# Buffers, banks and norm rows of a full decoder layer rearranged

### Which function is being tuned?

```python
h = layer_norm(x)
z = h @ w_in                      # u, q, three k/v pairs, gates
y_ssm = s5(u)                     # diagonal state-space scan, GLU, projection
y_nsa = sparse_attention(q, ...)  # compressed, selected and window branches
h = layer_norm(ALPHA * h + (gate_ssm * y_ssm + gate_nsa * y_nsa) @ w_out)
h = layer_norm(ALPHA * h + cross_attention(h, mem))
h = layer_norm(ALPHA * h + (silu(h @ w_gate) * (h @ w_up)) @ w_ffn_out)
```

### What was edited?

Slots 100, 128 and 132 are given out after the last k tile, 148, 168 and 176 earlier than before or newly; 16 and 20 are taken out between the v tiles and xv, since VA and memR lie there now; 152 comes later and 104 goes. The compression moves go from SyncE's queue to ScalarE's. The state-space inputs are turned by 16 transposes of two groups each, where 128 products with half an identity stood, and the copies of the result go in four parts; the state matrices are turned after the third k tile. The products for wo, xo and fout go to two banks by column halves, and the residual with its moments is taken by halves. The scale and shift rows are split into rounded high and low rows, stacked (44 partitions), and spread by one rounded product each. The memory turns and the filler products stand elsewhere around the first norm.

```diff
-FIRST_SLOTS, S5_IN_SLOTS, S5_SLOTS, EVERY = range(-16, 28, 4), (88, 92, 197.25), (108, *range(152, 168, 4)), len(TILES)
-STATES_IN = used("q", 7) + 0.5
+FIRST_SLOTS, S5_IN_SLOTS, O_SLOTS, S5_SLOTS, EVERY = range(-16, 28, 4), (88, 92, 197.25), (100, 128, 132), (108, *range(156, 168, 4)), len(TILES)
+STATES_BUILT, STATES_IN, BLOCKS_SCORED, HALF_SCORED = (used(*_tile) + 0.5 for _tile in (("k", 3), ("q", 7), ("gmn", 7), ("sso", 3)))
 PLACES = [
-    (0, EVERY, (*FIRST_SLOTS[0:4], *FIRST_SLOTS[6:])),
+    (0, EVERY, (*FIRST_SLOTS[0:4], *FIRST_SLOTS[6:8], *FIRST_SLOTS[10:])),
     (0, used("wo", 7), FIRST_SLOTS[4:6]),
+    (0, used("v", 3), FIRST_SLOTS[8:10]),
+    (STATES_BUILT, EVERY, O_SLOTS[1:]),
+    (STATES_BUILT, used("xo", 7), O_SLOTS[:1]),
     (STATES_IN, EVERY, (197.25,)),
     (STATES_IN, used("gmn", 7), (88, 92)),
     *((used("v", b), EVERY, (48 + 4 * b, 64 + 4 * b)) for b in range(4)),
@@ -99,16 +102,17 @@
     (used("w1", 0), used("gmn", 7), (116,)),
     (used("w2", 0), EVERY, (120, 124)),
     (used("gmn", 7), EVERY, (36,)),
+    (BLOCKS_SCORED, used("xo", 7), (148,)),
     (used("sso", 3), EVERY, (193,)),
     (used("sso", 3), used("xq", 7), (184, 188)),
-    (used("nsa", 4), EVERY, (136, *range(168, 184, 4))),
+    (HALF_SCORED, EVERY, (168, 176)),
+    (used("nsa", 4), EVERY, (136, 152, 172, 180)),
     (used("nsa", 7), EVERY, (140,)),
     (used("wo", 4), EVERY, (32,)),
-    (used("xq", 3), EVERY, (104,)),
-    (used("xv", 0), EVERY, (*FIRST_SLOTS[4:6], 128, 132)),
+    (used("xv", 0), EVERY, (*FIRST_SLOTS[4:6], *FIRST_SLOTS[8:10])),
     (used("xv", 7), EVERY, (112, 116, 184, 188))]
 
-SAME_COUNT = {104: 88, 172: 92}
+SAME_COUNT = {172: 92}
...
-    _free = sorted(f for f in _free if f[1] > _c)
+    _free = sorted((f for f in _free if f[1] > _c), key=lambda f: (f[0], f[0] and f[1], f[2]))
...
-LN_BANKS = (1, 1, 2, 1)
+LN_BANKS = (1, 1, 5, 2)
 SCORE_BANKS, TURN_BANKS, PV_BANKS = (1, 5, 0), (2, 3, 7), (6, 4)
 
-NSA_OUT, WO_OUT, XQ_OUT, XV_OUT, XO_OUT = (0, 5), 6, (0, 5), (0, 5), 1
+NSA_OUT, WO_OUT, XQ_OUT, XV_OUT, XO_OUT, FOUT_OUT = (0, 5), (6, 4), (0, 5), (0, 5), (1, 2), (0, 1)
 ROW_TURN = ((3, 7), (2, 4), (3, 7), (3, 7), (4, 6))
 XK_OUT, TH_TURN, XS_OUT, XP_TURN, OH_OUT, OH_TURN = (1, 2, 4, 6), (0, 5, 3, 7), (1, 2), (4, 6), (0, 5, 3, 7), (1, 2, 4, 6)
-SPREAD = (3, 7)
+SPREAD, MEM_TURN = (3, 7), (5, 6, 5, 6)
...
-            def s5_and_compression_moves():
-
-                sp_.wait_ge(kvc_ready, 4)
-                sp_.wait_ge(wst_ready, 8)
-                for zz in range(2):
-                    for e in range(2):
-                        src = kvcT[64 * e:64 * e + 64, 2 * zz:2 * zz + 2, :]
-                        dst = Xc[0][:, zz, e:NKV:2, :, :].rearrange("p h i n -> p h (i n)")
-                        for odd in range(2):
-                            sp_.dma_start(dst[64 * odd:64 * odd + 64], src[:, :, 256 * odd:256 * odd + 256]).then_inc(xc_landed, 16)
+            def output_rows():
...
+                if SLOTS[r] in O_SLOTS and FREED_BY[c] == used("k", 3):
+                    sp_.wait_ge(o_ready, 1)
+                elif SLOTS[r] == 148 and FREED_BY[c] == used("gmn", 7):
+                    sp_.wait_ge(cmp_done, 2)
+                elif SLOTS[r] in (168, 176) and FREED_BY[c] == used("sso", 3):
+                    sp_.wait_ge(score_done, 8)
+                elif SLOTS[r] in S5_IN_SLOTS and FREED_BY[c] == used("q", 7):
...
-                if t == 1:
-                    for j in range(4):
+                if t >= 1:
+                    for j in ((), (0,), (1, 2), (3,))[t]:
                         act.wait_ge(s5_turned, UT_TURNED + j + 1)
-                        copy(UT[:, 8 * j:8 * j + 8, :], bank[2 + j][:, :].rearrange("p (g n) -> p g n", g=8)).then_inc(
-                            ut_ready, 1)
+                        for q in range(2):
+                            for half in range(2):
+                                last = copy(UT[64 * half:64 * half + 64, 8 * j + q:8 * j + 8:2, :],
+                                            bank[2 + j][64 * q:64 * q + 64, :].rearrange("p (g n h) -> p h g n", g=4, h=2)[:, half])
+                        last.then_inc(ut_ready, 1)
             for t in range(4):
                 split(t + 10)
                 act.wait_ge(w_used, used("k", t))
                 copy(kT[:, t, :], bank[t % 2][:, :]).then_inc(k_ready, 1)
                 if t == 1:
                     copy(gate_ssm[:, :], bank[6][:, :]).then_inc(mix_gates_ready, 1)
-            for j in range(8):
-                act.wait_ge(s5_turned, WST_TURNED + j + 1)
-                copy(Wst[:, j // 4, 4 * (j % 4):4 * (j % 4) + 4, :], bank[2 + j % 4][:, :].rearrange(
-                    "p (g n) -> p g n", g=4)).then_inc(wst_ready, 1)
+                elif t == 2:
+                    for j in range(8):
+                        act.wait_ge(s5_turned, WST_TURNED + j + 1)
+                        copy(Wst[:, j // 4, 4 * (j % 4):4 * (j % 4) + 4, :], bank[2 + j % 4][:, :].rearrange(
+                            "p (g n) -> p g n", g=4)).then_inc(wst_ready, 1)
...
+            act.wait_ge(kvc_ready, 4)
+            act.wait_ge(wst_ready, 8)
+            for zz in range(2):
+                for e in range(2):
+                    src = kvcT[64 * e:64 * e + 64, 2 * zz:2 * zz + 2, :]
+                    dst = Xc[0][:, zz, e:NKV:2, :, :].rearrange("p h i n -> p h (i n)")
+                    for odd in range(2):
+                        act.dma_start(dst[64 * odd:64 * odd + 64], src[:, :, 256 * odd:256 * odd + 256]).then_inc(xc_landed, 16)
...
+            act.wait_ge(rows_landed[1], 32)
+            act.wait_ge(hres_ready, 2)
+            copy(sel_r[:, :], row_sel[:, :]).then_inc(rows_ready, 1)
+            copy(rows_hi_lo[:, :], late_rows[:, :]).then_inc(rows_ready, 1)
+            deviation(1)
             memory_copy(0)
+            turned_half(2, 0)
             memory_copy(1)
-            deviation(1)
             memory_copy(2)
+            turned_half(2, 1)
             memory_copy(3)
-            turned_rows(2)
             turned_rows(3)
...
-            lo(13)
...
-            def residual(b, n):
-
-                link(dve.scalar_tensor_tensor(out=hres[:, :], in0=hres[:, :], scalar=ALPHA, in1=bank[b][:, :], op0=ALU.mult,
-                                              op1=ALU.add))
-                moments_of(hres[:, :])
+            def residual(b, n, halves_of, whole):
+
+                for half in range(2):
+                    c = slice(256 * half, 256 * half + 256)
+                    if half == 0:
+                        dve.wait_ge(half_done, halves_of)
+                    else:
+                        dve.wait_ge(w_used, whole)
+                    link(dve.scalar_tensor_tensor(out=hres[:, c], in0=hres[:, c], scalar=ALPHA, in1=bank[b[half]][:, 0:256],
+                                                  op0=ALU.mult, op1=ALU.add))
+                    last = dve.bn_stats(bnst[:, 0, half, :], hres[:, c])
+                link(last)
+                dve.bn_aggr(lmv[:, :], bnst[:, 0, :, :]).then_inc(ln_local, 1)
                 layer_norm(n, hres[:, :])
...
+            dve.wait_ge(rows_ready, 2)
+            tt(rows_hi_lo[32:44, :], late_rows[32:44, :], rows_hi_lo[32:44, :].bitcast(F32), ALU.subtract).then_inc(rows_ready, 1)
+            residual(WO_OUT, 1, 2, used("wo", 7))
...
+                    if a == 0 and k == 2:
+                        for _ in range(2):
+                            mm(bank[7][:, 0:256], cold[:, 0:P], cold[:, 0:256], True, True)
...
-                        for g in range(8 * j, 8 * j + 8):
-                            for half in range(2):
-                                last = mm(bank[2 + j][64 * half:64 * half + 64, NCH * (g % 8):NCH * (g % 8) + NCH],
-                                          U1[:, g, :, :].rearrange("p r c -> p (r c)"), ident[:, half:P:2], True, True)
+                        for i in range(4):
+                            g = 8 * j + 2 * i
+                            last = pe.transpose(bank[2 + j][:, P * i:P * i + P],
+                                                U1[:, g:g + 2, :, :].rearrange("p g r c -> p (g r c)"), ident)
                         last.then_inc(s5_turned, 1)
+            def states_in():
+
+                pe.wait_ge(s5_in_ready, 2)
+                pe.wait_ge(ut_ready, 4)
+                for j in range(8):
+                    if j >= 4:
+                        pe.wait_ge(wst_ready, j - 3)
+                    for e in range(4):
+                        last = pe.transpose(bank[2 + j % 4][:, P * e:P * e + P],
+                                            Pw[:, j // 4, 4 * (j % 4) + e].rearrange("p j c -> p (j c)"), ident)
+                    last.then_inc(s5_turned, 1)
+                pe.wait_ge(mix_gates_ready, 1)
+                for gp in range(NGP):
+                    for ri in range(2):
+                        last = mm(bank[6][32 * (gp % 4):32 * (gp % 4) + 32, P * (gp // 4):P * (gp // 4) + P],
```

(156 more changed lines are left out.)

3 lines of the change are left out of this document (1 added, 2 removed).

### What does the profiler show before the change?

One profiled execution on the slowest core, in us unless ns is written; L12 is line 12 of the kernel. 1 busy time (PEld: TensorE's weight loads), 2 busy tenths in 40 slices (PEclk: granted clock), 3 DMA queues, 4 the chain that ended last, 5 costly groups with the idle time before them and its releaser, 6 DMA issues.

```text
span 351.8 us, 5564 instructions; the slowest of 8 cores (348.7 to 351.8 us)
## 1 busy us (share of the span) xinstructions
PE 337.7 (96%) x2261; PEld 210.2 (60%) x2261; DVE 171.2 (49%) x411; ACT 116.5 (33%) x217; POOL 26.1 (7%) x28
## 2 busy tenths in 40 slices
PE   7798999999999999999999999999999999999964
PEld 3586878665679885997568863646544433343311
DVE  3796699389790999563576732212410400000004
ACT  2948722122127113554387911204122020110200
POOL 3720000000000000000054400000000000000000
PEclk9899999999999999999999999899999999999997
DMA  7995466567884999999999999999999999999950
GB/s 200 327 307 188 110 193 178 164 198 225 229 259 123 243 251 348 328 339 334 319 319 339 334 282 306 331 337 333 336 311 324 343 325 328 315 341 335 341 181 30
DMA packets 28714, 96.36 MB, mean 274 GB/s; under 512 B 3256, under 2 KB 4920, under 8 KB 28560
## 3 DMA queue, kind: packets, MB, share of 16 engines
q1 hardware_dynamic: 28064, 93.97, 84.2%
q10 hardware_dynamic: 624, 2.03, 1.8%
HBM read 93.76 MB, written 0.26 MB: 267 GB/s over the span
## 4 chain that ended last, share of the span: by engine, by line
PE 83%; DMA 7%; DVE 5%; ACT 2%; issue 1%; SPq 0%; POOL 0%
PE bank L1112 76%; DMA slot<-w_fout 6%; PE bank L1140 5%; DMA slot<-w_u 2%; PE bank L1277 1%; PE bank L1161 1%; ACT hF L416 1%; DVE wlo L673 1%; PE bank L1514 1%; DVE bnst L679 1%; ACT hHi L391 1%; DVE Tc L673 0%; DVE hF L703 0%; DVE Sr L977 0%; DVE hLo L673 0%
## 5 line engine op out<-in xcount | busy, mean ns | idle before, releaser
L1112 PE MATMUL bank<-slot,aT 128*64 128x512 f32 (+2 forms) x352 | 68.3, 538 | 0.0
L1112 PEld LDWEIGHTS bank<-slot,aT 128*64 128x64 f32 x352 | 24.1, 137 | 36.3 <-issue 33.3
L399 ACT ACTIVATE whi<-slot 128x1024 fp32r<-128x1024 f32 x16 | 16.9, 1055 | 47.9 <-PE bank L1112 46.7
L1112 PE MATMUL bank<-hHi,whi 128*128 128x512 f32 x64 | 25.7, 401 | 0.0
L1112 PE MATMUL bank<-hLo,whi 128*128 128x512 f32 x64 | 25.0, 391 | 0.0
L1112 PE MATMUL bank<-hHi,wlo 128*128 128x512 f32 x64 | 25.0, 390 | 0.0
L1112 PE MATMUL bank<-whi,hHi 128*128 128x512 f32 x64 | 21.7, 403 | 3.1 <-ACT hHi L391 2.2
L1112 PE MATMUL bank<-slot,hown 128*64 128x512 f32 (+1 forms) x128 | 23.9, 506 | 0.0
L660 POOL TENSOR_SCALAR Sr<-Sr,winv,gates 128x512 f32<-128x512 f32 x16 | 12.4, 774 | 153.9 <-DVE winv L984 153.7
L1112 PE MATMUL bank<-slot,sT 128*64 128x512 f32 x88 | 20.6, 600 | 3.2 <-DMA slot<-w_fout 3.2
L673 DVE TENSOR_TENSOR wlo<-slot,whi 128x1024 fp32r<-128x1024 f32 x13 | 17.2, 1323 | 9.2 <-ACT whi L399 9.1
(11 more groups left out here) (253 smaller groups left out, 554.9 us busy)
## 6 DMA issues: line engine op xcount, KB each, us to landing
slot<-w_fin SPq DMA_DIRECT2D x32, 512.0 KB, 18.6
slot<-w_fout SPq DMA_DIRECT2D x22, 512.0 KB, 18.7
slot<-w_finb SPq DMA_DIRECT2D x16, 384.0 KB, 17.6
slot<-w_gms SPq DMA_DIRECT2D x8, 512.0 KB, 12.7
slot<-w_q SPq DMA_DIRECT2D x8, 512.0 KB, 6.7
slot<-w_gmn SPq DMA_DIRECT2D x8, 512.0 KB, 8.1
slot<-w_w SPq DMA_DIRECT2D x8, 512.0 KB, 6.6
slot<-w_nsa SPq DMA_DIRECT2D x8, 512.0 KB, 15.7
```

The costliest lines, as they stand in the source:

```text
L399: act.activation(whi[WHI_OF[c]][:, :], slot[SLOT_OF[tile]][:, :], ACT.Copy).then_inc(w_hi_ready, 1)
L1112: return pe.matmul(o, w, a, start=start, stop=stop)
```

### How fast was the old version?

| what | value |
|---|---|
| time, median of 3 runs | 353.56 us (352.15 to 354.77) |
| the profiled execution's own time | 353.59 us |
| its span, slowest core | 351.8 us (cores 348.7 to 351.8) |
| TensorE busy | 337.7 us, 96% |
| VectorE, ScalarE, GpSimd busy | 171.2, 116.5, 26.1 us |
| moved | 96.36 MB, mean 274 GB/s |
| chain that ended last | TensorE 83%, transfers 7%, VectorE 5% |
| TensorE waits for w_fout tiles | 3.2 us in 6 waits |

### Did it help?

New time over old: 0.9892, so faster.

| | before | after |
|---|---|---|
| time, median | 353.46 us | 349.78 us |
| ratio, 95% interval | | 0.9892 (0.9869 to 0.9915) |
| the profiled execution's time, its span | 353.59, 351.8 us | 350.14, 348.3 us |
| TensorE busy | 337.7 us | 332.2 us |
| reads of the core by 125 / 200 / 220 us, median of the 8 cores | 26.3 / 50.5 / 56.5 MB | 27.4 / 51.5 / 58.2 MB |

The reads are worked out: GB/s of the stretch from 0, times its length. The change saves 3.7 us, 1.1%. The ratios leave out runs in which one group of four cores fell behind the other at a lower clock, as one of the changed kernel's four did (371.73 us; without it the median is 349.42) and as every run of the kernel before did (372.0 us) on the chip of the first four experiments.

A forecast was written before the change was run, and what follows sets the result against it. Transfers were taken to stay the later side: 4.8 us from three slots plus 2.1 from the turning, 6.9, plus 0.5 of the tail, minus about 1 for imperfect overlap, gives 6.4 us saved: 347.2 us, range 343.0 to 351.0.

The forecast's parts named there:

- The transfers set the end: At the last w_fout tiles: transfers stay the later side, 19.48 us of the chain against 3.2 us of TensorE waiting.
- Three slots (100, 128, 132) free after the last k tile bring 4.8 us: Reads between 100 and 120 us: three more tiles of 0.52 MB, at 330 GB/s worth 4.8 us.
- Behind 120 us a new buffer buys next to nothing: Reads from 120 us on, at 299 then about 330 GB/s: buffers no longer limit; slots 148, 168, 176 gain next to nothing.
- The turning saves 2.1 us, and pulls the reads by as much: State-space inputs: 16 transposes at 1.8 us replace 128 products at 3.9; 2.1 us saved, transfers pulled forward as well.
- The first norm gives 2.5 us, the second 1.5, the last 0.5: TensorE at the three norms: cheaper spreads, less filler, residual by halves, moved memory turns save 2.5, 1.5 and 0.5 us.
- about 6 were worked out: TensorE ahead of w_fout: gains about 6 us, with 3.2 us already in hand.
- The strongest way to the other side: State turns ahead of the last k tile: TensorE waits for VectorE and ScalarE, slots late, 356 us; slower by over 1% 0.04.

The follow-up runs named there:

- the first four experiments: Changed kernel with old buffers, old input turning, state turns after the last k tile, or filler before fout: 362.99, 363.34, 365.80, 362.80 us at low clock.
- changed (second chip): The changed kernel itself, unaltered, run again as yardstick on a second chip: 351.34 us, 0.9895 of the kernel before.

### Why was the prediction right on the side and had the gain too large?

The forecast was 347.2 us, range 343.0 to 351.0, faster by over 1% at 0.78. Measured were 349.78 us: faster, inside the range, by 3.7 us where 6.4 were worked out. The range held because it was wide enough for a term that missed by 4 us; that part is luck. Whether the gain is over 1% is not settled either: the interval of the ratio, 0.9869 to 0.9915, covers 0.9 to 1.3%.

**The main cause.** The kernel moves 96 MB, nearly all of it weights, and the last w_fout tiles set its end. With 2.4 us of filler products put ahead of the first fout product the time rose only 0.5 us (351.34 to 351.83), and the wait of one core for w_fout fell from 4.0 to 1.6 us. So a saving counts as far as it brings the reads forward. The largest one is the turning of the state-space inputs at 53 us, 16 transposes for 128 products: 3.9 us of TensorE became 2.0, all that follows moved up by 1.95 us, and the slots behind it were released sooner. The changed kernel with the old buffers is at 0.9927 (0.9898 to 0.9956) of the kernel before, with the old turning as well at 0.9975 (0.9955 to 0.9995): 0.5% or 1.7 us, by the intervals 0.5 to 2.9 us, for the two ratios come from two chips. At a granted clock of 0.99 the turning was put back only together with the buffers. The buffers are worth 0.9 us (352.26 against 351.34, intervals overlapping), norms, halved banks and the rest 0.9 us (the 0.9975), which no run took apart.

**The transfers set the end** (step held). It was read from 19.5 us of w_fout in the chain of waits, against 3.2 us of waits charged to TensorE; the filler shows it. The Trainium skill, Perfetto Trace Analysis, section What "DMA-bound" means, says that a DMA-bound kernel can be bound on the 16 DMA engines themselves, among other things. The trace agrees: from 220 us to 300 us the eight cores of the changed kernel have a transfer share of 0.99 to 1.00, at 325 to 329 GB/s.

**Three slots (100, 128, 132) free after the last k tile bring 4.8 us** (failed; this is the step that made the gain too large). It took the reads between 100 and 120 us, 188 GB/s, to be held back by a lack of buffers that these three would end; the changed kernel reads 182 GB/s there. Two things were overlooked. The tile they wait for moved: the same change puts the turns of the state matrices ahead of it, so the first w1 tile goes out at 106.1 us instead of 102.4 (medians), and in between a core that read at 227 GB/s reads at 0 for 3 us. And a slot given early is only a loan: other slots come free at the v tiles just behind. By 125 us the kernel with the new buffers has read 27.5 MB and the one without 26.8, by 140 us both have read 31.85 MB. All six buffers together bring 0.9 us.

**Behind 120 us a new buffer buys next to nothing** (failed). The 330 GB/s of most of the second half were taken for all of it. From 140 to 320 us the kernel before reads at 320 to 335 GB/s in every stretch of 20 us but one: between 200 and 220 us it reads at 302 GB/s, with the old buffers in the changed kernel 307, with the new ones 326 (core 6 of each). What lies before explains it: between the sso tiles, used up at 175 us, and the first nsa product at 199 us (changed kernel, core 6) TensorE takes no weight tile, so nothing is released, and the queue runs low. In the kernel before the xv tiles issued from 205 to 210 us land in a median of 7.7 us, where the xk tiles issued from 180 to 190 took 20.2. The new buffers show exactly there, 57.6 against 58.1 MB by 220 us. Which of the six does it wasn't separated.

The reads by 220 us order the kernels better than those by 125 us, where the fourth row would lead with 4.9 us. For each its lead over the kernel before at 330 GB/s, beside the gain by the ratio to the kernel before on its own chip, at 353.5 us:

| kernel | read by 220 us | lead | gain |
|---|---|---|---|
| before | 56.54 MB | | |
| changed, old turning and old buffers | 56.98 | 1.3 us | 0.9 us |
| changed, old buffers | 57.64 | 3.3 | 2.6 |
| changed, state turns after the last k tile | 57.75 | 3.7 | 2.3 |
| changed (second chip) | 58.08 | 4.7 | 3.7 |
| changed (result) | 58.19 | 5.0 | 3.8 |

The reads are those of one execution each. Their rounding alone is about 0.1 MB, 0.3 us, and the same early TensorE work, the turning of the state-space inputs, starts up to 1 us apart in them, so the second and third of the changed kernels are not told apart.

**The turning saves 2.1 us, and pulls the reads by as much** (held as far as seen): 1.95 us on TensorE, 1.7 us in the time, with the interval given above.

**The first norm gives 2.5 us, the second 1.5, the last 0.5** (mechanism right, sizes off but for the second). The first xq product starts 1.5 us sooner beyond the 1.95 of the turning, but four of the memory turns (0.59 us) went into the xq products, and the turn of xq's first half is only 0.75 us ahead. The second norm gave 1.47 us. The last gave 0.25 us: its moments product begins 1.58 us after the end of TensorE's last fout product, after 1.83 before. The spreads between them shrank from 1.98 to 0.73 us (core 1), but TensorE then waits 0.92 us for VectorE's moments, and both halves of the last tile come with the same transfer. By the first fout product TensorE had gained 4.2 us, where about 6 were worked out. And with the transfers setting the end the 2.2 us of the first two norms can't count in full; all but turning and buffers is worth 0.9 us together.

**The strongest way to the other side** was that TensorE would wait for the moved state turns, the slots would come late and the kernel would be slower. It didn't come: TensorE has no wait there. But the move did hold the slots. Put back behind the last k tile, the turns let the reads lead by 1.2 MB at 110 us, and yet the kernel took 352.98 us, 1.6 us more than as changed, for TensorE then stood idle for 1.7 to 3.3 us in the state products, for a cause that stays open; the kernel before, with the turns in that place too, has no such idle time. So the move was dear in reads and, beside the new slots, still the better place.

The compression moves that went to ScalarE's queue were given no term. The Trainium skill, DMA: Bandwidth & Descriptors, section Issuing engines are not separate DMA queues, says that transfers of either queue share the same 16 engines and only issue time is saved. The trace agrees: 5.8 us of issuing left SyncE's queue, and on the same core these 128 KB moves now take a median of 13.4 us to land, in the middle of w1 tiles of 512 KB that take 10.9; before, issued behind the w1 tiles, they took 6.5. So they came onto the chain of the slowest core, which runs for 16.8 us through one of them. TensorE waited 0.8 and 0.4 us for ScalarE's copies behind them, on two of the eight cores; what that costs in the time no run shows.

### What carries over to other kernels?

When reads set the end, write down for every stretch how much has been read by then, and ask of a new buffer what releases it and when the next free one comes anyway: one that is free a few microseconds ahead of many others is made up for, one that is free ahead of a long stretch without releases counts. A move of work ahead of the tile whose use releases a buffer delays the reads, even if the moving engine never waits. TensorE time saved early pulls all reads behind it; the same time saved behind the last narrow stretch goes into the wait for the last weights.

### What did the runs show of the hardware?

- TensorE stood idle for 1.7 to 3.3 us on all eight cores, waiting for no semaphore, in a stream of 128 short products and on each core with 45 of them left, while six 512 KB reads were in flight, with one instruction transfer in the same stretch. With those reads issued 5.6 us later and the turns ahead of the last k tile, it doesn't happen. The cause is not isolated.
- One chip granted TensorE 0.93 to 0.96 of its clock in all eight cores, its slices in the second half at eight or nine tenths. The changed kernel with the filler ahead of fout took 362.80 us there and 351.83 us on a chip that granted 0.99, the one with the state turns behind the last k tile 365.80 and 352.98. No wait for w_fout was left there on any core of the four kernels that ran: on such a chip the same kernel has another bound.
- Eight cores reading together held 322 to 331 GB/s each, at a transfer share of 0.99 to 1.01, from 220 us to 300 us, in the kernel before and in the changed kernel on two chips.
